# Reciprocal roots in PSUM, pooling sums on GpSimd, and a pooled map computed twice

### What does this kernel compute?

```python
def rmsnorm(x, g):
    return x * lax.rsqrt(jnp.mean(x * x, axis=-1, keepdims=True) + RMS_EPS) * g

def pool_mixer(h, pool_w, pool_scale):          # layers 1 and 3
    for gi, w in enumerate((2, 4, 8, 16)):      # 256 channels each
        ...                                     # mean over [t - w/2, t + w/2 - 1]
        pooled = mean - xf
        outs.append(pooled @ pool_w[gi])
    return jnp.concatenate(outs, axis=-1) * pool_scale

def conv_ffn(h, w_up, conv_w, w_down):
    up = dwconv3(h @ w_up, conv_w)              # 2 x 2816 columns, width-3 convolution
    u, gt = jnp.split(up, 2, axis=-1)
    return (gelu(gt) * u) @ w_down

for i in range(4):
    h = rmsnorm(x, g[0])
    mix = attn_shortconv_mixer(h, ...) if i % 2 == 0 else pool_mixer(h, ...)
    x = x + rmsnorm(mix, g[1])
    y = conv_ffn(rmsnorm(x, g[2]), ...)
    x = x + rmsnorm(y, g[3])
```

### What was edited?

The reciprocal root of a norm is written back to PSUM, over the sums that it was made from (in `post`, to the bank of unit 3), and products read it there. A new `fit` gives both operands the shape of the PSUM halves. In pooling, channel chunks of window 2 are one subtraction; sums of chunks 2, 4, 5 and 6 go to GpSimd, those of 3 and 7 stay on VectorE. Buffers for pooling are a ring of four; the map's weights are loaded once per layer. The map is computed once for its squares, and again, when the root is there, for a VectorE product from PSUM and a GpSimd addition to x. The GELU is issued at once and not one chunk late; `ug` has six buffers for four; the side work is pulled more thinly, and the weight ring is smaller by 1,536 bytes. Rope multiplies its cosine from PSUM.

```diff
+    def fit(self, u, n, v):
         if n <= 512:
-            return self.bank(2 * u, 0, n), buf(0, n)
-        return self.unit(u, n // 2), self.two(buf(0, n))
+            return self.bank(2 * u, 0, n), v
+        return self.unit(u, n // 2), self.two(v)
...
-    def rstd(self, u, n, out):
-        pv, t = self.pair(u, n, self.nxt("nr", self.nrr))
-        self.act(t, pv, AF.Ln, bias=self.cst(0, 1), scale=1.0 / D)
-        self.act(out, View(...), AF.Exp, scale=-0.5)
+    def rstd(self, u, n, to=None):
+        to = u if to is None else to
+        a, b = (self.bank(2 * v, 0, n) if n <= 512 else self.unit(v, n // 2) for v in (u, to))
+        self.act(a, a, AF.Ln, bias=self.cst(0, 1), scale=1.0 / D)
+        self.act(b, a, AF.Exp, scale=-0.5)
...
     def prenorm(self, gname, x0, n, u=3):
...
-            self.stt("dve", self.ht(c, x0, x0 + n), self.xt(c, x0, x0 + n), self.pc(gname, c), r(0, n), ALU.mult, ALU.mult)
+            r, x = self.fit(u, n, self.xt(c, x0, x0 + n))
+            _, o = self.fit(u, n, self.ht(c, x0, x0 + n))
+            self.stt("dve", o, x, self.pc(gname, c), r, ALU.mult, ALU.mult)
...
     def post(self, su, x0, n, store=False):
-        self.rstd(su, n, r(0, n))
+        self.rstd(su, n, 3)
...
-            self.tt("dve", ev, ev, r(0, n), ALU.mult)
+            r, e2 = self.fit(3, n, ev)
+            self.tt("dve", e2, e2, r, ALU.mult)
...
     def pool_part(self, li, k, b0, b1):
...
+            if w == 2:
+                self.tt("pool", self.ht(c, o0, o1), at(h, o0 - 1, o1 - 1), at(h, o0, o1), ALU.subtract)
...
-            eng = "dve" if c % 2 else "pool"
+            eng = "dve" if c in (3, 7) else "pool"
...
-                self.evac(u, d, m, 3, self.pgt(d, d + 1), scale=self.psw(d, d + 1))
-        yield from self.post(3, o0, m)
+        for d in range(NCH):
+            u = mapped(d)
+            sq = self.nxt("sq", self.sqr)
+            pv, sv = self.fit(u, m, sq(0, m))
+            self.act(sv, pv, AF.Square, scale=self.psw(d, d + 1))
+            self.stat_mm(3, sq, m, d == 0, d == NCH - 1)
+            yield 1
+        r = self.nxt("hs", self.sets)
+        _, rv = self.fit(3, m, r(0, m))
+        st = self.unit(3, hm)
+        self.act(st, st, AF.Ln, bias=self.cst(0, 1), scale=1.0 / D)
+        self.act(rv, st, AF.Exp, scale=-0.5)
+        yield 1
+        rest = [b for b in self.sets if b is not r]
+        for d in range(NCH):
+            u = mapped(d)
+            v = self.nxt("rest", rest)
+            pv, vv = self.fit(u, m, v(0, m))
+            self.stt("dve", vv, pv, self.pgt(d, d + 1), rv, ALU.mult, ALU.mult)
+            yield 1
+            xv = self.xt(d, o0, o1)
+            self.tt("pool", xv, xv, v(0, m), ALU.add)
+            yield 1
...
     def ffn(self, li):
...
-                    self.pull(1 if self.light else 2)
+                    self.pull(1 if self.light else 1 + (c % 2 and ug))
...
-                    self.pull(4)
+                    self.pull(3)
...
     def attn_mixer(self, li):
...
         def rsq(bank, scale):
-            ln = ntmp()
-            self.act(ln(0, 512), self.bank(bank), AF.Ln, bias=self.cst(0, 1), scale=scale)
-            r = ntmp()
-            self.act(r(0, 512), ln(0, 512), AF.Exp, scale=-0.5)
-            return r
+            v = self.bank(bank)
+            self.act(v, v, AF.Ln, bias=self.cst(0, 1), scale=scale)
+            self.act(v, v, AF.Exp, scale=-0.5)
+            return lambda c0, c1, p0=0, p1=128: self.bank(bank, c0, c1, p0, p1)
```

More of the change, by code:

```diff
@@ L149, in pack_w_pool @@
 def pack_w_pool(w):
-    return np.ascontiguousarray(w.reshape(4, 2, 128, 256).transpose(0, 2, 1, 3).reshape(4, 128, 512))
+    return np.ascontiguousarray(w.reshape(4, 2, 128, 256).transpose(2, 0, 1, 3).reshape(128, 2048))
 class View:
@@ L527, in __init__ @@
         self.d_wout = dt("w_out", [2, 8, 128, 1024], F32, kind="ExternalInput").ap()
-        self.d_wpool = dt("w_pool", [2, 4, 128, 512], F32, kind="ExternalInput").ap()
+        self.d_wpool = dt("w_pool", [2, 128, 2048], F32, kind="ExternalInput").ap()
         self.d_wup = dt("w_up", [DEPTH, NFC, 128, 2048], F32, kind="ExternalInput").ap()
@@ L534, in __init__ @@
         self.xT = P.alloc(NCH * S, F32, "xT")
-        self.HW = S + 2
+        self.HW = S + 16
         self.hT = P.alloc(NCH * self.HW, BF16, "hT")
@@ L542, in __init__ @@
         self.psw = P.alloc(8, F32, "psw")
-        self.hsave = P.alloc(64, F32, "hsave")
+        self.wp = P.alloc(2048, BF16, "wp")
+        self.hsave = P.alloc(128, F32, "hsave")
         self.w_init()
@@ L548, in __init__ @@
         self.tmp_off = o
-        o += 4 * 4 * WMAX + 2 * 4 * WMAX
+        o += 16512
         self.act_off = o
@@ L556, in __init__ @@
         self.sqr = [P.alloc_at(self.sq_off + k * 2 * WMAX, WMAX, BF16, "sq") for k in range(4)]
-        self.ugr = [P.alloc_at(self.tmp_off + k * 4 * WMAX, WMAX, F32, "ug") for k in range(4)]
-        self.nrr = [P.alloc_at(self.tmp_off + (4 + k) * 4 * WMAX, WMAX, F32, "nr") for k in range(2)]
+        self.ugr = [P.alloc_at(self.tmp_off + k * 4 * WMAX, WMAX, F32, "ug") for k in range(6)]
         self.evs = [P.alloc_at(self.ev_off + k * 4 * WMAX, WMAX, F32, "ev") for k in range(8)]
@@ L562, in __init__ @@
         off = self.mix_off
[L563 to L566, removed]
+        offs = [off + 4 * WB * q for q in range(4)]
         assert off + 16 * WB <= SB_END
+        self.sets = [P.alloc_at(v, WB, F32, "hs") for v in offs]
         self.turn = {}
@@ L588, in two @@
         return View(v.ap.rearrange("p (a c) -> p a c", a=2), v.space, v.lo, v.hi, v.p0, v.p1)
-    def pair(self, u, n, buf):
+    def fit(self, u, n, v):
         if n <= 512:
-            return self.bank(2 * u, 0, n), buf(0, n)
-        return self.unit(u, n // 2), self.two(buf(0, n))
+            return self.bank(2 * u, 0, n), v
+        return self.unit(u, n // 2), self.two(v)
     def bank(self, b, c0=0, c1=512, p0=0, p1=128):
@@ L688, in dma_out @@
         return self.P.add(queue, lambda e: e.dma_start(out=dst_ap, in_=in_.ap), reads=[in_], dma=key, cost=width(in_) * 128 * 4 / 180.0)
-    WRING_BYTES = 17920
+    WRING_BYTES = 16384
     W_AHEAD = 10
@@ L789, in stat_mm @@
             self.mm(self.bank(2 * u + a, 0, h), self.ones(0, 128), sq(a * h, a * h + h), first, last)
-    def rstd(self, u, n, out):
-        pv, t = self.pair(u, n, self.nxt("nr", self.nrr))
-        self.act(t, pv, AF.Ln, bias=self.cst(0, 1), scale=1.0 / D)
-        self.act(out, View(t.ap if n <= 512 else t.ap.rearrange("p a c -> p (a c)"), t.space, t.lo, t.hi, 0, 128), AF.Exp, scale=-0.5)
+    def rstd(self, u, n, to=None):
[3 more added lines that the diff above has]
+        self.act(b, a, AF.Exp, scale=-0.5)
     def x_stat(self, u, x0, n):
@@ L804, in prenorm @@
         yield from self.x_stat(u, x0, n)
-        r = self.nxt("nr", self.nrr)
-        self.rstd(u, n, r(0, n))
+        self.rstd(u, n)
         yield 1
         for c in range(NCH):
-            self.stt("dve", self.ht(c, x0, x0 + n), self.xt(c, x0, x0 + n), self.pc(gname, c), r(0, n), ALU.mult, ALU.mult)
+            r, x = self.fit(u, n, self.xt(c, x0, x0 + n))
+            _, o = self.fit(u, n, self.ht(c, x0, x0 + n))
+            self.stt("dve", o, x, self.pc(gname, c), r, ALU.mult, ALU.mult)
             yield 1
@@ L813, in evac @@
         sq = self.nxt("sq", self.sqr)
-        pv, sv = self.pair(u, n, sq)
+        pv, sv = self.fit(u, n, sq(0, n))
         self.act(sv, pv, AF.Square, scale=1.0 if scale is None else scale)
-        pv, ev = self.pair(u, n, self.evs[d])
+        pv, ev = self.fit(u, n, self.evs[d](0, n))
         self.act(ev, pv, AF.Copy, scale=gain)
@@ L838, in pool_setup @@
         po_, go_ = PL.off[f"psc{o}"], PL.off[f"g{li}_1"]
+        self.dma_in("pool", self.wp(0, 2048), self.d_wpool[o], f"wp{o}")
         for gi in range(4):
@@ L841, in pool_setup @@
         self.tt("dve", self.pgt(0, 8), self.psw(0, 8), self.prm(go_, go_ + 8), ALU.mult)
-    OB = (0, 680, 1364, 2048)
+    OB = (0, 680, 1368, 2048)
     def pool_part(self, li, k, b0, b1):
@@ L849, in pool_part @@
         m = o1 - o0
[L850 to L854, removed]
+        keep = b0 - o0
         yield from self.x_stat(3, b0, n)
-        self.rstd(3, n, rb(32, 32 + n))
+        self.rstd(3, n)
         yield 1
@@ L860, in pool_part @@
             w = POOL_W[gi]
-            h, A = hb[c % 2], sm[c % 2]
-            t1 = min(o1 + 8, b1)
+            h = self.nxt("hs", self.sets)
+            A = self.nxt("hs", self.sets)
             def at(buf, a, b):
@@ L868, in pool_part @@
             else:
-                self.copy("pool", h(0, 8), self.hsave(c * 8, c * 8 + 8))
+                self.copy("pool", h(0, 8 + keep), self.hsave(c * 16, c * 16 + 8 + keep))
             if k == 2:
                 self.memset("pool", h(8 + m, 16 + m), 0.0)
-            self.stt("dve", at(h, o0, t1), self.xt(c, o0, t1), self.pc(f"g{li}_0", c),
-                     rb(o0 - b0 + 32, t1 - b0 + 32), ALU.mult, ALU.mult)
```

(51 more changed lines are left out.)

### What did one profiled run look like?

The page is one execution under the profiler, slowest core; times in us unless marked ns, Lnnn a source line. Parts: engine busy times, 40 slices in busy tenths (PEclk is TensorE's granted clock), DMA queues, the critical chain, the costliest instruction groups (busy, mean ns, idle before and its releaser), DMA issues.

```text
span 3431.2 us, 45155 instructions; the slowest of 8 cores (3411.6 to 3431.2 us)
## 1 busy us (share of the span) xinstructions
PE 2969.7 (87%) x17496; PEld 1603.9 (47%) x17496; DVE 2076.7 (61%) x2247; ACT 1853.3 (54%) x2301; POOL 1435.1 (42%) x1402
## 2 busy tenths in 40 slices
PE   4699987997987978999968999889879788799996
PEld 1232223664654645665633222346546455466664
DVE  3656556738477375556566664765674855648382
ACT  4488865435555445445336888743554455544342
POOL 3201135437466365434352111543554744535252
PEclk8799998999998989999989999989999999999998
DMA  7211134664644545665742111347546445367774
GB/s 161 54 16 28 19 45 65 109 104 77 99 75 72 94 67 88 99 110 94 116 75 41 28 22 28 56 82 114 90 69 98 78 75 91 67 100 134 114 137 91
DMA packets 100581, 272.93 MB, mean 80 GB/s; under 512 B 11152, under 2 KB 14224, under 8 KB 100368
## 3 DMA queue, kind: packets, MB, share of 16 engines
q0 software_dynamic: 88704, 246.45, 45.3%
q1 hardware_dynamic: 11664, 23.58, 2.3%
HBM read 508.02 MB, written 8.39 MB: 151 GB/s over the span
## 4 chain that ended last, share of the span: by engine, by line
PE 59%; DVE 16%; issue 10%; ACT 7%; POOL 6%; SPq 1%; DMA 1%; POOLq 0%; ACTq 0%; DVEq 0%
PE ps L613 59%; DVE ug L648 7%; DVE ev L638 3%; ACT ug L628 2%; POOL xT L638 2%; DVE sm L638 2%; ACT pt L628 1%; SPq L684 1%; POOL act L638 1%; POOL tmp L638 1%; ACT sq L628 1%; POOL hT L638 1%; ACT L628 1%; POOL sm L638 1%; ACT nr L628 1%
## 5 line engine op out<-in xcount | busy, mean ns | idle before, releaser
L613 PE MATMUL ps<-hT,w 128*128 128x346 bf16 (+4 forms) x9728 | 1680.5, 327 | 284.3 <-DVE ug L648 202.6
L613 PEld LDWEIGHTS ps<-hT,w 128*128 128x128 bf16 x9728 | 929.1, 100 | 921.3 <-DVE ug L648 257.8
L648 DVE SCALAR_TENSOR_TENSOR ug<-ps,prm,ug 128x676 f32<-128x676 f32 (+2 forms) x1056 | 947.6, 922 | 378.2 <-ACT ug L628 343.1
L628 ACT ACTIVATE ug<-ps,prm 128x688 f32<-128x688 f32 (+2 forms) x528 | 431.3, 827 | 486.8 <-PE ps L613 413.5
L613 PE MATMUL ps<-act,w 128*128 128x344 bf16 (+2 forms) x4224 | 636.8, 309 | 1.1 <-DVE ug L648 1.0
L628 ACT ACTIVATE pt<-ps,cst 128x1024 bf16<-128x1024 f32 x512 | 558.8, 1114 | 106.6 <-PE ps L613 105.4
L638 POOL TENSOR_TENSOR act<-ug,ug 128x684 bf16<-128x684 f32 (+2 forms) x264 | 446.2, 1691 | 337.0 <-ACT ug L628 310.2
L613 PEld LDWEIGHTS ps<-act,w 128*128 128x128 bf16 x4224 | 412.9, 98 | 209.0 <-DVE ug L648 2.5
L638 DVE TENSOR_TENSOR ev<-ev,nr 128x684 f32<-128x684 f32 (+3 forms) x144 | 225.8, 1580 | 411.5 <-ACT nr L628 411.5
L628 ACT ACTIVATE sq<-ps 128x512 bf16<-128x512 f32 (+3 forms) x184 | 122.8, 671 | 539.7 <-PE ps L613 539.1
L638 POOL TENSOR_TENSOR xT<-xT,ev 128x684 f32<-128x684 f32 (+4 forms) x180 | 309.8, 1738 | 108.3 <-DVE ev L638 108.0
(11 more groups left out here) (90 smaller groups left out, 2028.1 us busy)
## 6 DMA issues: line engine op xcount, KB each, us to landing
w<-w_up POOLq DMA_DIRECT2D x264, 512.0 KB, 5.8
w<-w_dn POOLq DMA_DIRECT2D x192, 352.0 KB, 5.5
w<-w_in POOLq DMA_DIRECT2D x72, 256.0 KB, 4.5
w<-w_out POOLq DMA_DIRECT2D x64, 256.0 KB, 4.3
xT<-xT SPq DMA_DIRECT2D x32, 256.0 KB, 18.3
cos<-cosT SPq DMA_DIRECT2D x12, 256.0 KB, 3.2
sin<-sinT SPq DMA_DIRECT2D x12, 256.0 KB, 3.6
w<-w_pool POOLq DMA_DIRECT2D x24, 128.0 KB, 3.0
```

Source lines behind the costliest of these rows:

```text
L613: self.P.add("pe", lambda e: e.matmul(out.ap, lhsT.ap, rhs.ap, start=start, stop=stop), reads=[lhsT, rhs], writes=[out], cost=max(60.0, 2. ...
L628: op = self.P.add("act", lambda e: e.activation(out=out.ap, in_=in_.ap, func=func, **kw), reads=reads, writes=[out], cost=act_ns(out, len( ...
L648: self.P.add(eng, lambda e: e.scalar_tensor_tensor(out=out.ap, in0=in0.ap, scalar=sc, in1=in1.ap, op0=op0, op1=op1), reads=reads, writes=[ ...
```

### What were the times without the change?

| what | us |
|---|---|
| median of 3 runs (lowest, highest) | 3430.93 (3426.22, 3471.43) |
| the profiled execution, its span | 3432.75, 3431.2 |
| PE busy | 2969.7 (87%) |
| VectorE (DVE) busy | 2076.7 (61%) |
| ScalarE (ACT) busy | 1853.3 (54%) |
| GpSimd (POOL) busy | 1435.1 (42%) |
| chain that ended last | PE 59%, DVE 16%, issue 10%, ACT 7%, POOL 6% |

### What was expected?

It took PE waiting on a busy VectorE in six pooling up stages as the limit, with PE's matmuls as floor; 165 us from the pairs plus about 20 elsewhere gave 3431 - 185 = 3246, predicted 3245 us, range 3180 to 3330.

### Faster or slower?

The kernel now needs 6.6% less time.

| | before | after |
|---|---|---|
| median us | 3430.93 | 3212.66 (3210.80 to 3220.59, 4 runs) |
| ratio to before | 1 | 0.9336, 95% interval 0.925 to 0.9422 |
| profiled span us | 3431.2 | 3209.2 |
| PE / VectorE / ScalarE / GpSimd busy us | 2969.7 / 2076.7 / 1853.3 / 1435.1 | 2936.1 / 1827.0 / 1781.9 / 1355.7 |
| PE, VectorE in the chain that ended last | 59%, 16% | 70%, 8% |

VectorE lost 250 us of busy time, and GpSimd 79 although it was given more sums.

A forecast was written before the change was run, and what follows sets the result against it.

The forecast's parts named there:

- VectorE's work in the longest of six up stages with pooling beside them: In the 172 us up stretch, VectorE's busy time was estimated to fall from 136.6 to about 107 us.
- The 16 gain products: Up-stage VectorE products with two SBUF operands, 1.98 us each; one operand in PSUM takes 31.6 us to about 15.
- Pooled values no longer wait in the down stage's buffers: Pooled values leave the down stage's buffers, so thinner pulling spreads the chain over up and down, where VectorE has room.
- PE's floor is 182 us a pair of up and down stage: 1228 matmuls at 0.148 us make 182 against 217 average; six pairs return at most 210 us, 165 taken.
- Mapping twice adds 32 matmuls a pair: The second mapping raises an up and down pair from 1196 to 1228 matmuls, at 0.148 us each.
- About 20 us elsewhere: Faster products at the attention ends and in the other thirds give about 20 us.
- GpSimd, with more sums, and a longer chain would hold PE at the stage ends: Pooling chain runs past the down stage; PE waits some 35 us at each of six ends: 3450 us, slower 0.02.

### Why was the prediction right in size, and wrong in one of its reasons?

**The main cause**, the largest that the runs isolate, is that VectorE's products with a norm's reciprocal root no longer have two SBUF operands. With two, such a product of some 684 elements took 0.85 to 5.9 us, the long ones all beside GpSimd work; with the root in PSUM it took at most 0.87, beside GpSimd or not. VectorE's work in the longest pooling up stage fell from 137 us to 103 with all side work still in the stage (93 in the changed kernel, which moves part of it to the down stage), and PE's wait for the convolution there from 38 us to 6. With the roots of the residual norm and of the norm ahead of the up stage moved to PSUM alone, the old kernel went from 3431 to 3345 us (ratio 0.9742), the largest gain of any part tried alone. The pooling norm's root counts for 21 to 24 us more, measured by putting it back. Built up in this way the roots of the chunks' norms make 107 to 110 us. Taken away from the changed kernel together with two of the six `ug` buffers (which hold the convolution's results) they cost some 100 us; the buffers alone cost 11 to 14, measured with the old rate of pulling and one map, so some 86 to 89 are left for the roots. That is two fifths to half of the 218 us.

The attention's roots moved to PSUM too. Its stage in layer 2 became 26 us shorter, but the one in layer 0, with the same edits, only 6; no run took these edits by themselves, so what the root's place is worth there is not shown.

The Trainium skill, "SBUF — State Buffer", section "Who interferes with whom", says that a VectorE instruction with two SBUF inputs contends with a GpSimd instruction that reads SBUF, and that one with at most one SBUF input, outside the modes that use two ports, does not. The trace agrees, with the 0.85 to 5.9 us and 0.87 us above, and with the convolution, one operand in PSUM, at 903 to 935 ns in the old kernel too.

Point by point, with what the prediction said:

- *VectorE's work in the longest of six up stages with pooling beside them will go from 136.6 to about 107 us.* Right: with all side work still in the up stage it needed 102.6 us of a 128 us stage.
- *The 16 gain products go from 31.6 us to about 15.* Right: 13.6 us with this part alone.
- *Pooled values no longer wait in the down stage's buffers (the second mapping), so the thinner pulling spreads the pooling chain over up and down stages, where VectorE has room.* As a reason for the gain this step failed. The chain did spread: six up stages shrank by 278 us and their down stages grew by 108. But with the old rate of pulling the same kernel took 3200 us, no more than the 3213 of the change, and with the map computed once and buffered 3215. Once VectorE's products are cheap, the chain fits where it was; moving it only moves PE's matmuls from one stage to the other.
- *PE's floor is 182 us a pair of up and down stage against 217 on average, so at most 210 us come back; 165 are taken.* Right in size: the pairs gave 170 us and average 190. The bound itself was set too low. Its 1196 matmuls are those of the longest pair; the six pairs, in the same stretches, average 1149, and with 32 more at 0.148 us that is 175 us, which leaves some 250 us to come back. In the kernel with the old rate of pulling PE was busy for 175 us in a pair of 184. That a guess below a bound that was too low came out at 170 is in part luck.
- *Mapping twice adds 32 matmuls a pair* (4.7 us at that price). It cost nothing that shows: with one map and the old rate of pulling the kernel took 3215 us, with two 3200.
- *About 20 us elsewhere.* Under-sized: 52 us, 26 of them in the attention of layer 2 with its first chunk and 10 after the last down stage.
- *GpSimd, with more sums, and a longer chain would hold PE at the stage ends.* Did not come: GpSimd's busy time fell from 1435 to 1356 us. It too had been held up: its 512 wide additions to x in the attention went from 1646 to 1262 ns. They stayed at 1646 with the chunks' roots alone in PSUM, and were at 1263 with only the attention's there.

Two things the prediction did not name. A PE that waits also loses its clock: in the six up stages a matmul took 758.9/4640 = 0.164 us of busy time before at a mean granted clock of 0.89 to 0.94, and 650.0/4352 = 0.149 after at 0.97 to 1.00; 0.014 x 4640 = 66 us go with that. In the down stages a matmul became slightly dearer, 337.0/2293 = 0.147 us before and 416.6/2770 = 0.150 after, which takes some 10 us back. The prediction's floor, priced at full clock, held this gain without saying so. And the parts do not add: the pooling sums and the prompt GELU, some 15 us each alone, gave about 6 together on top of the roots. There the six pairs did gain 20 us, but the last two chunks of layer 1 went from 325 to 333 us.

What stays open is about 60 us of the pairs. Between the old kernel with roots, sums and GELU (3340 us, six pairs 1232) and the changed one with one map, the old rate of pulling, four `ug` buffers and the pooling root in SBUF (3242 to 3259, pairs 1170) lie the ring of four pooling buffers in place of two and two, the map's weights loaded once, slightly other chunk borders, and the smaller weight ring; the attention differs too, outside the pairs. The ring does not shorten GpSimd's full stretches: the longest in the third up stage of layer 0 is 33.5 us without it and 33.4 with it. One difference shows in the waits: ScalarE waits 16.4 us in all for GpSimd's `hsave` copies without the ring, and 2.6 with it. What that is worth was not tried.

### What carries over to other kernels?

Look at the shortest, median and longest time of one VectorE group. If the median is far above the shortest (1470 ns against 848 here) and GpSimd works beside it, the cure may be another place for one operand, not less work. A root that ScalarE makes from PSUM can go back to the bank that it came from, if that bank is not wanted for the next sum. And before paying for a second computation in order to move work out of a full stage, ask whether the stage stays full once its dear instructions are cheap.

### What did the runs show of the hardware that was not expected?

A VectorE product of 0.85 us took up to 5.9 us when both operands were in SBUF, and the longest lay over three GpSimd products of 1.6 us each. A single late product can make PE wait: in the old kernel with roots, sums and GELU a pooling product with its root still in SBUF took 3.77 us, and PE then waited 1.8 us for the convolution's product that VectorE did next. GpSimd gains as well when VectorE reads PSUM: the same 512 wide addition took 1262 ns for 1646. And a share of the cost of a stalled PE is paid afterwards: in the same kernel PE was busy for 2.8 us of one slice of 6 us, and in the next the granted clock was 0.50, where it had been 1.00 from 998 to 1034 us.
